# Hybrid decoder trunk on eight cores: another order for the first loads of x and weights, and for the squares that go with it

### Which function is being tuned?

```python
def rmsnorm(x, g):
    xf = x.astype(jnp.float32)
    y = xf * lax.rsqrt(jnp.mean(xf * xf, axis=-1, keepdims=True) + RMS_EPS)
    return (y * g.astype(jnp.float32)).astype(x.dtype)

def swiglu(x, w_gate, w_up, w_down):
    return (jax.nn.silu(x @ w_gate) * (x @ w_up)) @ w_down

# each layer: FFN, mixer, FFN (D_MODEL = 1024, D_FF = 2816)
x = x + 0.5 * swiglu(rmsnorm(x, g[0]), ffn_w_gate[layer, 0], ffn_w_up[layer, 0], ffn_w_down[layer, 0])
h = rmsnorm(x, g[1])
# layer 0: x += [attention | short convolution] projected out; layer 1: x += pooled mixer
x = x + 0.5 * swiglu(rmsnorm(x, g[2]), ffn_w_gate[layer, 1], ffn_w_up[layer, 1], ffn_w_down[layer, 1])
```

### What does the change do?

The x of s1 is issued when weight tile 0 has landed, the x of s2 when weight tile 2 has landed. Weight 1 is issued when weight 0 has landed (before: when x of s0 had), weight 2 (and 3 right behind it) when x of s1 has, weight 4 and all behind it when x of s2 has. The squares of s1 are made in one go behind (0,1), and summed at once inside (0,2); the norm of s2 moves from units (0,2) to (1,0) to units (1,0) to (1,2), so that its `stat` stands one unit ahead of the end of s1 where it stood three ahead.

```diff
         self.load_x(g0, 0, 4)
         U.constants_in()
-        self.load_x(g0, 1, 2)
-        self.load_x(g0, 2, 2)
+        self.load_x(g0, 1, 2, [(S.w[0], 0)])
+        self.load_x(g0, 2, 2, [(S.w[2], 2)])
         U.begin()
         self.preload(AF.Ln)
-        self.ring.gate[1] = S.xload.get((0, 0, KC - 1))
+        self.ring.gate[1] = S.w[0], 0
+        self.ring.gate[2] = S.xload.get((0, 1, KC - 1))
+        self.ring.gate[4] = S.xload.get((0, 2, KC - 1))
         self.ring.pump()
...
         f1, f2 = self.fresh(n0, 1), self.fresh(n0, 2)
-        hooks = {(0, 0): ((), (f1[0],)), (0, 1): ((f1[1],), (f1[2],)), (0, 2): ((f1[3],), (f1[4], f2[0])),
-                 (0, 3): ((f2[1],), (f2[2],)), (1, 0): ((f2[3],), (f2[4],))}
+        hooks = {(0, 1): ((), (f1[0], f1[2])), (0, 2): ((f1[1],), (f1[4],)),
+                 (1, 0): ((), (f2[0],)), (1, 1): ((f2[1],), (f2[2],)), (1, 2): ((f2[3],), (f2[4],))}
```

### Where does the old version spend its time?

The page is one execution under the profiler, slowest core; times in us unless marked ns, Lnnn a source line. Parts: engine busy times, 40 slices in busy tenths (PEclk is TensorE's granted clock), DMA queues, the critical chain, the costliest instruction groups (busy, mean ns, idle before and its releaser), DMA issues.

```text
span 2406.5 us, 42388 instructions; the slowest of 8 cores (2404.0 to 2406.5 us)
## 1 busy us (share of the span) xinstructions
PE 2326.7 (97%) x15536; PEld 1475.1 (61%) x15536; DVE 867.8 (36%) x1748; ACT 674.7 (28%) x1510; POOL 287.2 (12%) x513
## 2 busy tenths in 40 slices
PE   6999999999999998999999999989999999989998
PEld 3555655666666665666656665556666666656665
DVE  3222576522242226222432237653223322372224
ACT  4111166321121114212231115632112211151111
POOL 0001143000100000001000013400000001030000
PEclk9999999999999998999999999999999999989999
DMA  7438422444445442544564434354443644334442
GB/s 163 80 66 137 64 41 45 68 82 72 69 71 88 68 83 43 98 70 76 106 149 69 91 58 72 57 71 71 69 73 50 99 70 65 62 62 80 68 73 75
DMA packets 68408, 184.96 MB, mean 77 GB/s; under 512 B 9616, under 2 KB 18256, under 8 KB 67920
## 3 DMA queue, kind: packets, MB, share of 16 engines
q0 software_dynamic: 53568, 157.34, 40.3%
q1 hardware_dynamic: 14640, 24.90, 3.7%
HBM read 329.58 MB, written 11.99 MB: 142 GB/s over the span
## 4 chain that ended last, share of the span: by engine, by line
PE 89%; DVE 5%; ACT 3%; issue 2%; DMA 1%; DVEq 0%; ACTq 0%; SPq 0%; POOLq 0%
PE ps_gupair L311 69%; PE ps_bk L311 19%; DVE sb_hT L727 2%; DVE sb_xs L890 1%; ACT sb_reg L617 1%; DMA sb_wring<-wgu 0%; DMA sb_xs<-xin 0%; PE ps_bk L417 0%; DVE sb_xs L701 0%; DVE sb_xs L735 0%; ACT sb_rp L545 0%; DVE sb_rp L790 0%; ACT ps_bk L553 0%; ACT sb_reg L599 0%; ACT ps_bk L555 0%
## 5 line engine op out<-in xcount | busy, mean ns | idle before, releaser
L311 PE MATMUL ps_gupair<-sb_hT,sb_wring 128*128 128x384 bf16 (+4 forms) x8688 | 1337.6, 317 | 8.8 <-DVE sb_hT L727 4.8
L311 PEld LDWEIGHTS ps_gupair<-sb_hT,sb_wring 128*128 128x128 bf16 x8688 | 852.4, 98 | 489.5 <-issue 21.1
L694 DVE TENSOR_TENSOR sb_ovl<-sb_rp,ps_gupair 128x384 bf16<-128x384 f32 (+4 forms) x528 | 279.1, 529 | 968.8 <-PE ps_gupair L311 961.9
L526 ACT ACTIVATE sb_rp<-ps_gupair 128x384 f32<-128x384 f32 (+4 forms) x528 | 248.7, 471 | 993.6 <-PE ps_gupair L311 989.9
L311 PE MATMUL ps_bk<-sb_ovl,sb_wring 128*128 128x384 bf16 (+4 forms) x2312 | 374.5, 315 | 2.4 <-DVE sb_xs L884 2.4
L311 PE MATMUL ps_gupair<-sb_ovl,sb_wring 128*128 128x384 bf16 (+4 forms) x2312 | 374.5, 315 | 1.1 <-DVE sb_xs L884 0.5
L311 PEld LDWEIGHTS ps_bk<-sb_ovl,sb_wring 128*128 128x128 bf16 x2312 | 226.1, 98 | 127.9 <-issue 3.6
L311 PEld LDWEIGHTS ps_gupair<-sb_ovl,sb_wring 128*128 128x128 bf16 x2312 | 226.2, 98 | 126.3 <-issue 1.7
L918 POOL DMA_DIRECT2D sb_wring<-wgu x176 | 93.5, 533 | 1204.1 <-PE ps_gupair L311 1062.4
L545 ACT ACTIVATE sb_rp<-sb_xs 128x384 f32<-128x384 f32 (+4 forms) x168 | 84.6, 503 | 430.2 <-DVE sb_xs L701 430.1
L727 DVE SCALAR_TENSOR_TENSOR sb_hT<-sb_xs,sb_cst,ps_bk 128x384 bf16<-128x384 f32 (+4 forms) x280 | 148.7, 584 | 29.9 <-ACT ps_bk L555 28.4
(11 more groups left out here) (122 smaller groups left out, 814.7 us busy)
## 6 DMA issues: line engine op xcount, KB each, us to landing
sb_wring<-wgu POOLq DMA_DIRECT2D x176, 512.0 KB, 6.2
sb_wring<-wd POOLq DMA_DIRECT2D x128, 352.0 KB, 5.5
sb_wring<-wmi POOLq DMA_DIRECT2D x46, 256.0 KB, 5.5
sb_wring<-wmo POOLq DMA_DIRECT2D x16, 256.0 KB, 5.2
sb_xs<-xin SPq DMA_DIRECT2D x4, 768.0 KB, 17.6
y_main<-sb_xs SPq DMA_DIRECT2D x8, 384.0 KB, 2.4
sb_xs<-xin SPq DMA_DIRECT2D x4, 400.0 KB, 7.9
sb_xs<-xin SPq DMA_DIRECT2D x1, 1536.0 KB, 7.8
```

Of the source, the lines that this page charges most:

```text
L311: return self.e.matmul(out, lhsT=lhsT, rhs=rhs, start=start, stop=stop)
L526: self.e.activation(out=M.rp[:, sl.i, 0:n], in_=M.bank[ug.i][:, 0:n], func=AF.Silu).then_inc(S.silu.h, S.silu.tick((g.i, f, j, s.idx)))
L694: self.e.tensor_tensor(out=M.aT[:, j, s.c0:s.c1], in0=M.rp[:, sl.i, 0:n], in1=M.bank[uu.i][:, 0:n], op=ALU.mult).then_inc(S.a.h, S.a.tick( ...
```

### How long did it take before?

| what | us |
|---|---|
| median time of 3 runs | 2409.81 (2408.49 to 2458.55) |
| profiled execution, span of its slowest core (core 5) | 2406.5 |
| spans of the 8 cores | 2404.0 to 2406.5 |
| TensorE matmul busy | 2326.7 (97%) |
| VectorE, ScalarE, GpSimd busy | 867.8, 674.7, 287.2 |
| TensorE busy in the first of the 40 slices of 60.2 us | six tenths |

### What did the forecast say?

The prediction took TensorE to bound the kernel from about 43 us on. 2 us gained at the start and some more behind s1, against 2 us lost to the norm of s2, summed to near nought: 2408.5 us, range 2402 to 2415.

### What happened to the run time?

New time over old: 1.0025, so close to no change.

The changed kernel takes 2415.4 us (median) against 2409.26 us for the kernel before in the same session; the ratio is 1.0025, 95% interval 1.0016 to 1.0035, some 6 us slower.

The account below looks back on a forecast made before the run.

Parts of the forecast that it names:

- TensorE bounds the kernel, and only the start counts: Whole kernel: TensorE bounds it from about 43 us on; only the dense stretch's begin and new TensorE stalls behind it count.
- The first unit starts 1.7 us earlier, as x of the later sub-tiles no longer competes: Start: with x of s1 and s2 held back, the first unit begins at about 16 us instead of 17.63.
- Weight 1 comes at 23 us instead of 26.4: Start: weight 1 beside x of s1 needs 8.9 us from about 12 us, plus some 2 us of latency.
- Weight 2 comes at 28 to 30 us, and 2 us of gain are left behind it: Start: weight 2 waits for a landing before issue; of the 3.4 us gained on weight 1 about 2 are left.
- The two waits for a landing: Loads up to weight 2: two waits for a landing before issue, put at about 2 us each.
- 1.5 to 2.5 us of new stall ahead of s2: Norm of s2 behind (1,2): about 5.5 us of matmuls cover its short lead; 1.5 to 2.5 us of new stall.
- a way of 8.9 us from a unit's silu to the last gate matmul: Before, with s1's stat behind (0,2): its last gate matmul started 8.9 us after that unit's silu; s2 gets the same lead.
- The slow side: Chained loads leave DMA engines idle, weight 3 lands past 36 us, the dense stretch starts 4 us later: 2414 us.

### Why was the prediction wrong?

The forecast was 2408.5 us, within 2402 to 2415, from about 2 us gained at the loads and about 2 us lost ahead of the second later sub-tile (s2). The kernel became some 6 us slower, a ratio of 1.0025 (1.0016 to 1.0035), at 2415.4 us. That is only 0.4 us past the end of the range, but the sum behind it failed: it came to near nought. The loss came as forecast, the gain did not. The cause is two new waits of TensorE in the first 58 us: it waits 2.2 to 4.0 us for the third weight tile (weight 2, as they are counted from 0), whose load is not issued before x of the second sub-tile (s1) has landed, and 2.5 us for the norm of s2. Without the first wait (weights 2 and 3 issued right behind weight 1) the kernel stands at 1.0006 of the time before instead of 1.0025; with the norm of s2 one unit earlier, at 1.0015; without both, the mean core span is 5.0 us under the changed kernel and 0.9 us under the kernel before. Against the kernel before, the first wait stands in the place of others: TensorE's waits for weights in the start come to 3.3 us a core on average, 2.3 before, and 1.1 without the wait for x of s1. The 1.0 us more of these and the 2.5 us ahead of s2 are 3.5 of the 4.1 us by which the mean core span grew.

- *TensorE bounds the kernel, and only the start counts.* Right. From the last gate chunk of s2 on, every core of the changed kernel needs 2351.1 to 2353.8 us to the end, however late it got there, and before it was 2351.6 to 2353.7 us.
- *The first unit starts 1.7 us earlier, as x of the later sub-tiles no longer competes.* Wrong. It starts at 17.5 us on average over the cores, 17.7 before. In the kernel before, the later x had been issued behind x of the first sub-tile on the same queue, so holding it back freed little; this reading is argued, no run isolates it. The Trainium skill, "DMA: Bandwidth & Descriptors", section "Queues, rings and completion order", says that each DMA engine takes up the descriptors of one queue in ring order; the two starts, 0.2 us apart, fit that.
- *Weight 1 comes at 23 us instead of 26.4.* Right in direction, and in size on some cores: on four of eight the second unit follows the first with no wait, where before TensorE waited until 25.8 to 26.6 us. The other four still wait, until 24.7 to 25.3 us, 0.3 to 1.4 us earlier than before instead of 3.4.
- *Weight 2 comes at 28 to 30 us, and 2 us of gain are left behind it.* This is the step that failed. The unit that needs weight 2 began at 29.1 to 32.1 us over the cores, 30.7 on average, and on most cores its first matmuls ran at a lower granted clock. The first multiply of s1's norm came at 37.3 us on average, 1.7 us later than before instead of 2 us earlier. The two waits for a landing were in the sum at 2 us each. The first emptied nothing, as other transfers were still running (share of the DMA engines 0.94 to 0.99 from 8 to 16 us on core 7). At the second, the wait for x of s1, the engines of core 7 stood at a share of 0.37 and 0.30 for 8 us, 5.3 us of transfer time lost (3.5 us on average over the cores), and weight 2 took 7.03 us from issue to landing, where the forecast's own terms, 2 us of latency and 3.3 of transfer, make 5.3; weight 3 was issued right behind it. Two further terms were put at nothing: from the start of that unit to the multiply it is 5.3 us on the two cores at full clock and 6.8 to 7.0 us on the six others, where it had been 4.7 us on the four cores that waited for weight 2 before. Eight sums now stand there in one go instead of four, and the lower clock stretches the gate and the sums. With weights 2 and 3 issued right behind weight 1 the same multiply came at 33.8 us: the forecast gain of 2 us (1.8 against before) is what the new order gives, sums and all, when this wait is not in it. Of the fixed part of such a transfer the Trainium skill says, on the same page in "Anatomy of one DMA — SWDGE (gpsimd) path", that it is about 2.0 us, most of it the wait for the receipt of the last byte; no run here isolates it, and the 7.03 us hold more.
- *1.5 to 2.5 us of new stall ahead of s2.* Right in size, 2.5 us on each core, though the working does not give it: a way of 8.9 us from a unit's silu to the last gate matmul, with 5.5 us of matmuls to cover it, would leave 3.4 us. The cover was 5.5 us, but the way measured 7.97 us (50.18 to 58.15 on core 7); the 8.9 us came from a place where the squares of the next sub-tile stood in ScalarE's queue, 1.75 us of them; they do not stand here, and the last multiply follows the first 0.9 us sooner. On the old loads the new places of squares, sums and stat alone made the kernel some 3 us slower (ratio 1.0013, 1.0003 to 1.0023) and the mean core span 3.4 us longer.
- *The slowest core.* The sum was made for one core. The chained landings set the cores apart: in the changed kernel the last gate chunk of s2 starts at 53.8 us on the quickest core and 58.2 us on the slowest, and the time is that of the slowest. The mean core span grew by 4.1 us, the time by some 6. The spread of the cores over the timed executions follows the wait for x of s1: 7.0 us on average in the changed kernel and 6.3 with the norm of s2 earlier, both of which have the wait; 4.1 without the wait, 3.6 with the new places of the norms on the old loads, and 3.6 before.
- *The slow side.* The forecast named it: the chained loads leave the DMA engines idle between them, 2414 us. The empty engines came true; the rest of that path did not. It had weight 3 land late and the dense stretch start 4 us later: no core waited for weight 3, the last gate chunk of s1 came only 0.8 us later on average (42.2 us, 41.4 before), and it took the stall ahead of s2 to reach 2414 us. That the number is close is in part luck.

How the slowing divides between the two causes depends on which is taken first: 3.1 us of mean core span for the wait and 1.4 us for the late norm, each taken from the changed kernel, 3.4 us for the places of the norms alone added to the kernel before. Taking the wait out gives more than it cost against the kernel before, as the new loads without it are ahead of the old ones. The intervals of the single ratios overlap, so the division rests on the core spans and the traces; averages over the four cores of a die scatter by 0.6 to 1.0 us, over 9 to 48 of them for each kernel.

### What carries over to other kernels?

Making a load wait for another load to land can empty the transfer queue, as it did here when nothing else was in flight: look at the DMA share between the links, and chain only loads whose data are needed a full landing time (here up to 7 us) after the link is released. When norm work is moved to match a new load order, count its whole latency (sum, table load, Ln, Exp, eight multiplies) against the matmuls that are left to cover it; here one unit more of cover (16 matmuls of 0.164 us, 2.6 us) took 2.2 us of stall away. And where the metric is the slowest of several cores, forecast the slowest core, since waits on transfers end at different times on each.

### What was not expected of the hardware?

- After the wait of 4.00 us for weight 2 core 7 ran at the lower of TensorE's two levels, 1.2 instead of 2.4 GHz: the granted clock was 0.50 from 33 to 35 us, and eight gate matmuls took 2.66 us. They took 1.51 us on cores 1 and 2, at a granted clock of 1.00, which had waited 2.74 and 2.23 us, but 2.29 us on core 5, which had waited 2.48. So a wait costs more than its length on some cores, and its length alone does not say on which. In the kernel before four cores ran the unit behind the wait for weight 1 as slowly: 2.35 to 2.83 us, after waits of 1.15 to 2.43 us.
- The same load of weight 2 let TensorE go on at 29.14 us on one core and at 32.13 us on another; before, with everything in the queues at once, weight 1 did so at 25.54 to 26.62 us.
